# Moving the value stage's first splits, the gate dots and the residual add in an attention block on 8 cores

## What was changed

- On ScalarE the high splits of x columns 1 and of value weights 0 move from behind the drain to a place between the eviction of block 1 and that of block 0; on VectorE the low splits move in the same way.
- The gate dots run one step later: dot d-1 in step d, and dots 14 and 15 both in step 15. The loads of their operands are issued later too.
- The loads of `x_res` and `final_row` are issued after the first of the projection's own late loads, and no longer behind all of them.
- In the tail GpSimd adds the residual for three of the four chunks, where it multiplied with the final gain before; VectorE adds it for the last chunk and multiplies all four with the gain.

The diff, without the line that names a semaphore anew:

```diff
@@ -456,14 +456,15 @@
                 if d + 2 < KT:
                     load_xc(d + 2)
                 load_wv(d + RAW_SLOTS)
-                if d + 2 < KT:
-                    load_ada_g(d + 2)
+                if 1 <= d < KT - 1:
+                    load_ada_g(d + 1)
             for i in range(WIDEN, 2 * KT):
+                if i == WIDEN + 1:
+                    sp.wait_ge(pv_done, KT)
+                    sp.dma_start(x_res[:], x_own).then_inc(x_res_loaded, 16)
+                    sp.dma_start(final_row[:], final_in.broadcast_to((P, D))).then_inc(final_loaded, 16)
                 load_wv(i)
 
-            sp.wait_ge(pv_done, KT)
-            sp.dma_start(x_res[:], x_own).then_inc(x_res_loaded, 16)
-            sp.dma_start(final_row[:], final_in.broadcast_to((P, D))).then_inc(final_loaded, 16)
             for c in (0, 2, 1, 3):
                 sp.wait_ge(*((z_normed, c + 1) if c < CH // 2 else (z_normed_by_act, c - CH // 2 + 1)))
                 sp.dma_start(out[:, c * BANK:(c + 1) * BANK], y_out[:, c * BANK:(c + 1) * BANK]).then_inc(stored, 16)
@@ -649,12 +650,13 @@
                 for e in {0: (), 1: (), 2: (0,), 3: (1, 2), 4: (3, 4)}.get(place, (place,)):
                     if e < len(LAST):
                         softmax_exp(e)
+                if place == PAIRED[0] + 4:
+                    split_xc_hi(1)
+                    split_wv_hi(0)
                 for jb in paired_at(place - 4):
                     take_aT_hi(jb)
                 if place == XC_PLACE:
                     split_xc_hi(0)
-            split_xc_hi(1)
-            split_wv_hi(0)
 
             for d in range(KT + 1):
                 if d >= 1:
@@ -706,11 +708,13 @@
             for k in range(3, KT):
                 split_wv_hi(KT + k)
             for c in range(CH):
-                act.wait_ge(z_ready, c + 1)
+                if c < CH - 1:
+                    act.wait_ge(z_ready, c + 1)
+                else:
+                    act.wait_ge(z_last_ready, 1)
                 nc.scalar.activation(junk[:, c * BANK:(c + 1) * BANK], z[:, c * BANK:(c + 1) * BANK], ACT.Square, accum_out=z_ssq[:, c:c + 1]).then_inc(z_ssq_ready, 1)
             act.wait_ge(z_rstd_ready, 1)
-            act.wait_ge(z_gained, CH - 1)
-            act.wait_ge(z_gained_last, 1)
+            act.wait_ge(z_gained, CH)
             for c in range(CH // 2, CH):
                 cc = slice(c * BANK, (c + 1) * BANK)
                 nc.scalar.activation(y_out[:, cc], y_out[:, cc], ACT.Copy, scale=z_rstd[:]).then_inc(z_normed_by_act, 1)
@@ -893,13 +897,14 @@
                     invert_sums(jb)
                 for jb in paired_at(place - 2):
                     combine(jb)
+                if place == PAIRED[0] + 5:
+                    split_xc_lo(1)
+                    split_wv_lo(0)
                 for jb in paired_at(place - 5):
                     take_aT_lo(jb)
                 for n in last_gate_steps(place):
                     if n + 2 < G_STEPS:
                         split_wg_lo(n + 2)
-            split_xc_lo(1)
-            split_wv_lo(0)
 
             for d in range(KT + 1):
                 if d >= 1:
@@ -909,9 +914,10 @@
                     split_wv_lo(d)
                 if 1 <= d < KT - 1:
                     split_xc_lo(d + 1)
-                if d < KT:
+                if 1 <= d < KT:
+                    gate_dot(d - 1)
+                if d == KT - 1:
                     gate_dot(d)
-                if d == KT - 1:
                     dve.wait_ge(gate_dotted, KT)
                     nc.vector.tensor_tensor(gate_cols[:], mod_dot[:, 2, :], cols[:, 2, :], ALU.add).then_inc(gate_cols_ready, 1)
 
@@ -929,16 +935,31 @@
                 split_wv_lo(KT + k)
             dve.wait_ge(x_res_loaded, 16)
             dve.wait_ge(gate_row_ready, CH)
-            for c in range(CH):
+            dve.wait_ge(final_loaded, 16)
+
+            def gate_y(c):
                 cc = slice(c * BANK, (c + 1) * BANK)
                 dve.wait_ge(y_done, c + 1)
                 nc.vector.tensor_tensor(z[:, cc], bank(psA, c), gate_row[:, cc], ALU.mult).then_inc(y_gated, 1)
-                dve.wait_ge(y_gated, c + 1)
-                nc.vector.tensor_tensor(z[:, cc], z[:, cc], x_res[:, cc], ALU.add).then_inc(z_ready, 1)
-
-            dve.wait_ge(final_loaded, 16)
-            dve.wait_ge(z_ready, CH)
-            nc.vector.tensor_tensor(y_out[:, D - BANK:D], z[:, D - BANK:D], final_row[:, D - BANK:D], ALU.mult).then_inc(z_gained_last, 1)
+
+            def apply_final(c):
+                cc = slice(c * BANK, (c + 1) * BANK)
+                if c < CH - 1:
+                    dve.wait_ge(z_ready, c + 1)
+                else:
+                    dve.wait_ge(z_last_ready, 1)
+                nc.vector.tensor_tensor(y_out[:, cc], z[:, cc], final_row[:, cc], ALU.mult).then_inc(z_gained, 1)
+
+            gate_y(0)
+            gate_y(1)
+            apply_final(0)
+            gate_y(2)
+            apply_final(1)
+            gate_y(3)
+            dve.wait_ge(y_gated, CH)
+            nc.vector.tensor_tensor(z[:, D - BANK:D], z[:, D - BANK:D], x_res[:, D - BANK:D], ALU.add).then_inc(z_last_ready, 1)
+            apply_final(2)
+            apply_final(3)
             dve.wait_ge(z_ssq_ready, CH)
             nc.vector.tensor_reduce(z_sum[:], z_ssq[:], axis=mybir.AxisListType.X, op=ALU.add).then_inc(z_sum_ready, 1)
             dve.wait_ge(z_rstd_ready, 1)
@@ -1039,11 +1060,11 @@
                 pool.wait_ge(o_ssq_ready, 4 * half + 4)
                 rsqrt_mean(o_rstd[:, 4 * half:4 * half + 4], o_ssq[:, 4 * half:4 * half + 4], DV, o_ms, o_rstd_ready, half + 1)
 
-            pool.wait_ge(final_loaded, 16)
+            pool.wait_ge(x_res_loaded, 16)
             for c in range(CH - 1):
                 cc = slice(c * BANK, (c + 1) * BANK)
-                pool.wait_ge(z_ready, c + 1)
-                nc.gpsimd.tensor_tensor(y_out[:, cc], z[:, cc], final_row[:, cc], ALU.mult).then_inc(z_gained, 1)
+                pool.wait_ge(y_gated, c + 1)
+                nc.gpsimd.tensor_tensor(z[:, cc], z[:, cc], x_res[:, cc], ALU.add).then_inc(z_ready, 1)
             pool.wait_ge(z_sum_ready, 1)
             rsqrt_mean(z_rstd[:], z_sum[:], D, z_ms, z_rstd_ready)
 
```

More of the change, by code:

```diff
@@ L268, in build_program @@
     gate_cols_ready, gate_diag_ready, gate_row_ps, gate_row_ready = sem("gate_cols_ready"), sem("gate_diag_ready"), sem("gate_row_ps"), sem("gate_row_ready")
-    y_gated, z_ready, z_ssq_ready, z_sum_ready, z_ms, z_rstd_ready, z_gained, z_gained_last, z_normed, z_normed_by_act = sem("y_gated"), sem("z_ready"), sem("z_ssq_ready"), sem("z_sum_ready"), sem("z_ms"), sem("z_rstd_ready"), sem("z_gained"), sem("z_gained_last"), sem("z_normed"), sem("z_normed_by_act")
+    y_gated, z_ready, z_ssq_ready, z_sum_ready, z_ms, z_rstd_ready, z_gained, z_last_ready, z_normed, z_normed_by_act = sem("y_gated"), sem("z_ready"), sem("z_ssq_ready"), sem("z_sum_ready"), sem("z_ms"), sem("z_rstd_ready"), sem("z_gained"), sem("z_last_ready"), sem("z_normed"), sem("z_normed_by_act")
     def tile_ps(i, width):
```

## The program it belongs to

```python
mod = c_act @ ada_w[i] + ada_b[i]
shift, scale, gate = jnp.split(mod[:, None, :], 3, axis=-1)
h = rmsnorm(x, norm_g[i]) * (1.0 + scale) + shift
y = diff_attention(h, ...)      # softmax(q1 k1) - lam * softmax(q2 k2), times v;
                                # rmsnorm(o, subln_g) * silu(gate_proj) @ w_out
x = x + gate * y
return rmsnorm(x, final_g)
```

## Baseline

| what | value |
|---|---|
| median of 3 runs | 731.91 us (730.31 to 745.17) |
| the profiled execution's own time | 728.59 us |
| span of its slowest core (core 4) | 726.8 us (cores 719.8 to 726.8) |
| TensorE matmul busy | 617.2 us, 85% |
| VectorE, ScalarE, GpSimd busy | 526.0, 313.6, 167.3 us |
| chain that ended last | PE 67%, DMA 16%, DVE 10%, ACT 3%, issue 2%, POOL 1% |
| DMA | 156.79 MB, mean 216 GB/s |

### Its profile

The page is one execution under the profiler, slowest core; times in us unless marked ns, Lnnn a source line. Parts: engine busy times, 40 slices in busy tenths (PEclk is TensorE's granted clock), DMA queues, the critical chain, the costliest instruction groups (busy, mean ns, idle before and its releaser), DMA issues.

```text
span 726.8 us, 8727 instructions; the slowest of 8 cores (719.8 to 726.8 us)
## 1 busy us (share of the span) xinstructions
PE 617.2 (85%) x3320; PEld 536.4 (74%) x3320; DVE 526.0 (72%) x589; ACT 313.6 (43%) x393; POOL 167.3 (23%) x96
## 2 busy tenths in 40 slices
PE   4454555547999999999999999998899999997994
PEld 2333343336898999899998889986799999996783
DVE  0787778876666666666665789858889877787976
ACT  4422222234443334333332322464666555547762
POOL 0000000000121222111113997423133223243002
PEclk9977666767999999999999999999999999999997
DMA  7999999999544333444332323442799888847692
GB/s 185 345 339 314 344 345 343 343 317 333 181 151 145 145 121 130 141 146 145 130 118 74 106 77 110 161 157 82 267 312 306 303 276 268 291 160 282 196 349 92
DMA packets 34459, 156.79 MB, mean 216 GB/s; under 512 B 3953, under 2 KB 4209, under 8 KB 21873
## 3 DMA queue, kind: packets, MB, share of 16 engines
q1 hardware_dynamic: 34418, 156.23, 64.3%
HBM read 155.16 MB, written 1.05 MB: 215 GB/s over the span
## 4 chain that ended last, share of the span: by engine, by line
PE 67%; DMA 16%; DVE 10%; ACT 3%; issue 2%; POOL 1%; ACTq 0%; POOLq 0%; DVEq 0%
PE psA L1081 26%; DMA ada<-ada_T 16%; PE psA L1133 13%; PE psB L1066 7%; PE psB L1230 6%; PE psB L1109 6%; PE psA L1250 5%; DVE ada L809 3%; PE psA L1143 1%; DVE wv_lo L721 1%; PE psA L1174 1%; DVE hT_lo L734 1%; DVE wq_lo L721 1%; DVE z L937 1%; DVE tT_lo L721 1%
## 5 line engine op out<-in xcount | busy, mean ns | idle before, releaser
L1081 PE MATMUL psA<-hT_hi,q_tilde_hi 128*128 128x512 f32 (+5 forms) x384 | 113.6, 350 | 4.5 <-DVE q_tilde_lo L721 1.6
L1081 PE MATMUL psA<-hT_hi,q_tilde_lo 128*128 128x512 f32 (+5 forms) x384 | 110.2, 341 | 0.0
L969 POOL TENSOR_TENSOR x_square_sum<-x_square_sum,x_squares 128x1024 f32<-128x1024 f32 x15 | 35.8, 2386 | 323.1 <-ACT x_squares L482 323.1
L1081 PE MATMUL psA<-hT_lo,q_tilde_hi 128*128 128x512 f32 (+5 forms) x384 | 110.1, 341 | 0.0
L762 DVE TENSOR_TENSOR scores<-psA,scores 128x1024 f32<-128x1024 f32 (+3 forms) x96 | 71.4, 751 | 46.3 <-PE psA L1081 46.3
L809 DVE SCALAR_TENSOR_TENSOR ada<-ada,c_row 128x2048 f32<-128x2048 f32 x32 | 73.2, 2287 | 23.4 <-DMA ada<-ada_T 23.4
L1158 PE MATMUL psA<-wq_hi,hq_hi 128*128 128x512 f32 x60 | 30.0, 649 | 69.5 <-DVE hq_lo L721 69.5
L476 ACT ACTIVATE q_tilde_hi<-psB 128x512 fp32r<-128x512 f32 x64 | 38.2, 598 | 107.3 <-PE psB L1066 107.3
L1081 PEld LDWEIGHTS psA<-hT_hi,q_tilde_hi 128*128 128x128 f32 x384 | 68.0, 189 | 13.9 <-issue 4.4
L1158 PEld LDWEIGHTS psA<-wq_hi,hq_hi 128*128 128x128 f32 x60 | 16.8, 309 | 79.8 <-issue 77.0
L1081 PEld LDWEIGHTS psA<-hT_lo,q_tilde_hi 128*128 128x128 f32 x384 | 70.4, 188 | 6.5 <-issue 0.2
(11 more groups left out here) (147 smaller groups left out, 1247.1 us busy)
## 6 DMA issues: line engine op xcount, KB each, us to landing
ada<-ada_T SPq DMA_DIRECT2D x32, 1024.0 KB, 15.9
wv_raw<-w_vo SPq DMA_DIRECT2D x32, 1024.0 KB, 6.4
wk<-w_k SPq DMA_DIRECT2D x32, 512.0 KB, 5.0
wg_raw<-w_g SPq DMA_DIRECT2D x64, 256.0 KB, 3.6
ada_gate<-ada_T SPq DMA_DIRECT2D x16, 1024.0 KB, 6.8
wq_raw<-w_q SPq DMA_DIRECT2D x15, 1024.0 KB, 17.4
xT<-x_T SPq DMA_DIRECT2D x16, 512.0 KB, 3.5
x_cols_raw<-x_cols SPq DMA_DIRECT2D x16, 512.0 KB, 7.9
```

Of the source, the lines that this page charges most:

```text
L1081: last = nc.tensor.matmul(psA[:, to:to + c1 - c0], qt[m][a][:, kk, jb * P:(jb + 1) * P], hT[(2 * g + kk) % 4][b][:, c0:c1], start=(kk == 0 ...
```

## Forecast, written ahead of the run

TensorE was taken as nearly always busy from about 504 us, leaving three gaps: the value stage's start, its end and the tail. 1.5 + 1.5 - 0.3 + 0 = 2.7 us on 731.3 us gave 734.0 us, range 730.0 to 738.5 us.

## Timing with the edit

The edit cost 0.82% of the run time.

The changed kernel took 737.15 us (median of 5 runs, 736.05 to 751.52). The kernel before took 731.91 us in the same comparison (median of 5 runs, 729.75 to 770.85). One run of the changed kernel and two of the kernel before fell in a slower state, in which the cores of one die or of both show a lower granted clock; all ratios here compare the other runs. The ratio is 1.0082 with a 95% interval of 1.006 to 1.0105, so the change costs about 6 us. It is slower by a clear amount and still within 2%.

The account below looks back on a forecast made before the run.

Parts of the forecast that it names:

- the start: Value stage's start: a wait removed and a larger one added, about 1.5 us late, plus 1 to 2 us for the clock.
- the boundary: Value stage's end: later dots delay low part 15 and the gate's diagonal up to half a us or save 1.5; counted -0.3.
- the late product: Value stage's start: the product needing the last eviction starts at about 516.2 us, 4.7 us later, behind the moved splits.
- the 2.7 us wait: Value stage's start: TensorE's longest wait for the low part of tT, 2.7 us, goes, with no dot in step 0.
- 6.7 us of products: Value stage's start: the same products follow the late one to 522.9 us, where the value product began at 521.0 us before.
- the clock: After TensorE's idle gap of over 5 us at the value stage's start, a lowered clock adds 1 to 2 us.
- The further 1.5 us: Value stage's start: another 1.5 us if GpSimd's scaling of the x columns also holds up the eviction.
- the tail: Kernel's end: GpSimd needs 1.3 us per chunk, VectorE 0.7 us; sum over chunks at 719.5 to 720.5 us, counted 0.
- the residual load: The residual load, issued earlier by the change, isn't waited for.

## Review

### Why the prediction was right in its direction, and where its sum failed

**The outcome.** Forecast were 734.0 us and a loss of 2.7 us on a base of 731.3 us, a base that is none of the measured times (the kernel before took 731.91 us); measured were 737.15 us and a ratio of 1.0082, about 6 us. The direction and the main mechanism were right, the sum was less than half of the loss. That the time still lies in the forecast range, 730.0 to 738.5 us, is owed to the range's width: the two terms that missed, the start and the boundary, missed in the same direction.

**The main cause.** The first splits were put between the evictions of blocks 1 and 0, behind TensorE's last transposes. With this move alone the kernel took 733.2 us against 729.2 us (ratio 1.0054, 1.0035 to 1.0072); with everything but this move 729.65 us (1.0007). TensorE's second weighing product, the first that needs those two evictions, waited 5.73 us in place of 1.11 us for its input. With the splits one place earlier, in the time in which ScalarE and VectorE wait for TensorE anyway, the start took 19.3 us in place of 24.6 us.

**Right: the late product.** The forecast was that this second weighing product starts 4.7 us later, as its input now stands behind the splits on ScalarE and VectorE. It was 4.6 us (6.32 to 10.94 us after the first product, median of the cores).

**Wrong: where the long wait stands.** The prediction put the 2.7 us wait for a low part of `tT` at the stage's start and took it off there; that is the step that failed. The 2.7 us wait stands at the stage's end, ahead of the last value product, and the one at the start was 0.9 us (timeline of TensorE, core 4 before):

```profile
521.05 0.39 PE L1230 MATMUL psB<-wv_hi,tT_hi 128*128 128x256 f32 x1 [0.87 <-DVE tT_lo L721]
...
659.85 0.40 PE L1230 MATMUL psB<-wv_hi,tT_hi 128*128 128x256 f32 x1 [2.73 <-DVE tT_lo L721]
```

It was also said that 6.7 us of products follow the late one up to the first value product. At full clock they are 8.52 us, as the kernel with only the splits put back shows, and the 9.55 us before were these and the wait. So the 4.6 us late start was relieved by 1.0 us there and not by 2.7 us. The prediction then went from 1.9 to 1.5 us late for a wait that it gave as 0.2 us, which would be 1.7 us; the stretch up to the weighing of step 2 did shrink by 0.4 us. Without the clock the start loses 4.6 - 1.0 - 0.4 = 3.2 us, not 1.5 us. Nor were the later dots needed for that relief: with the splits alone moved, and the dot still in step 0, the start took 24.49 us against 24.56 us in the changed kernel. The further 1.5 us, should GpSimd's scaling of the x columns hold up the last eviction, did not come: the low split of the weights in front of it took 2.29 us as before (core 1).

**Nearly right: the clock.** The prediction added 1 to 2 us, 1.5 us in its sum, for the low clock after the gap. It was 10.58 - 8.52 = 2.1 us, with a granted clock of 0.50 for some 4 us. In sum the start lost 5.35 us against a forecast of 3.0 us.

**Wrong: the boundary.** The prediction counted -0.3 us for the later dots. The last low part of `tT` did get ahead of the gate's diagonal on GpSimd, as it held possible: TensorE's wait for it fell from 2.7 to 1.5 us in the median core (1.3 us on core 1), and the product behind it ran at full clock (3.13 us in place of 4.63 us). What was missed is that the diagonal then runs later, meets VectorE's next splits and pushes them onto GpSimd's roots (2.94 us in place of 1.02 us), so that TensorE waits 2.5 us for the gated output and on six of the eight cores starts the projection at a lower clock. From the last value product to the first projection product it took 8.63 us in place of 5.28 us. In sum boundary and projection lost 0.7 + 1.1 = 1.8 us. Two kernels that differ only in the dots and their loads put the dots at 0.28% or 2 us; this is net of 1.4 us that the later dots gain at the start where the splits are not moved.

**Nearly right: the tail.** The prediction gave it 0. In the trace the stretch behind the projection is 10.86 us against 10.90 us. By runs, the tail together with the earlier residual load gained 0.2% (0.9979, 0.9967 to 0.999), about 1.5 us. The traces show 0.1 us of it from the first weighing product to the end (222.05 against 222.18 us in the median core); where the rest comes from stays open. It was said that the residual load isn't waited for; no wait for it shows up in either trace.

**The parts against the whole.** The three parts measured singly give 0.54 + 0.28 - 0.21 = 0.61%, against 0.82% (0.60 to 1.05%) for the whole, measured in another comparison. The intervals meet. The parts also aren't independent: the 0.28% counts the 1.4 us (0.2%) that the later dots gain at the start, and with the splits moved this gain isn't there. That would close the gap; no run tests it alone, and no further cause is ruled out.

### What to carry to other kernels

In a queue that runs in order, work moved "ahead of the last evictions" belongs in front of the wait that those evictions have, not behind it: look at where the engine sits idle (5.71 us ahead of the evictions of blocks 1 and 0 on ScalarE) and at which of its instructions TensorE waits for next. Before a wait is booked as a gain, find its clock time and not only its length in the list of waits. And price a gap on TensorE twice, once as the gap and once as the low clock behind it, the second as a range: the same wait of 2.73 us cost from nothing to 2.35 us of clock here.

### What the runs showed of the hardware that was not expected

An instruction of 4 columns on GpSimd took 2.94 us in place of 1.02 us while VectorE ran a 128x2048 subtraction, so even so small an instruction on the critical path lost 1.92 us, most of the 2.28 us of the VectorE instruction beside it.

The length of a gap alone did not tell what the clock behind it cost. With only the splits moved, TensorE waited 2.73 us ahead of the last value product on all 8 cores, and its 24 matmuls then took 3.14 us on four cores at a granted clock of 1.00, 4.37 us on one, and 5.49 us on three at 0.50; in the kernel before, 4.63 us on every core behind the same wait. With the splits put back, one core took 4.64 us behind a wait of 1.81 us and another 3.13 us behind a wait of 2.96 us. What decides between them these runs don't show.
